# A decoder trunk on eight cores: buffers placed by the scheduler, an earlier first norm, and two-head products in 64-column halves

## The diff under test

- Buffers: a PSUM bank or pair, an F32 temporary and a `rstd` half become a `Buf`, given a place when the scheduler reaches its first operation. All eight banks are one pool.
- Cost model: a PE start after a gap costs more; PE results arrive 0.2 us later, others 0.13.
- Priorities: side stages come first on PE alone; on other engines the main stage does.
- Pooling: the first norm (`pool_norm`, squares in U) may start after the ninth of 22 up-projection steps. Window-16 sums go to GpSimd.
- Attention: the norm goes to U, Q and the outputs to `h`. Score products of the two 64-row halves alternate. Sums (`ones1`) and outputs are separate products of 64 columns, one half of the PSUM partitions for each head parity. All blocks of key head 0 come first, with Q chunks between them. The second norm's first half precedes the second half of the output projection.
- K is projected once (128 columns for both key heads) and copied by four activations.
- x: the first two pieces, in halves, go first; the weights wait for them; the last two pieces come during the first up projection.
- Last tile: the down projection runs over 512 tokens, then 170, with the final norm of the 512 recorded between.

```diff
+EARLY = 8
+DGROUPS = [(0, 6), (6, 11), (11, 17), (17, 22)]
...
+            for b in op.bufs:
+                if b.slot is None:
+                    p = place(b, s)
+                    b.slot = p[3]
...
-        pu = [psb(f"pu{i}", [128, 1024], F32) for i in range(3)]
-        pd = [psb(f"pd{i}", [128, 512], F32) for i in range(2)]
+        PS = psb("ps", [128, 4096], F32)
...
+        PRIO = {"main": (1, 0), "side": (0, 1), "early": (0, 2)}
...
+            dbuf = [(view(pAB[i]), i_pab(i)) for i in range(2)]
+            for g, chunks in ((0, (0, 1)), (1, (2, 3)), (3, (6,)), (2, (4, 5)), (3, (7,))):
+                for c in chunks:
+                    cur_, ck = sums("pool" if g == 3 else "dve", c)
+                    differ(c, cur_, ck)
...
+            for rows, ks, vb, mask in parts:
+                sc = P.buf("ps", 2)
+                pe([mmf(pv(sc, e * 512, e * 512 + n, 0, rows, same if full else hq), KT[64 * e:64 * e + 64, g, ks:ks + rows],
+                        h[64 * e:64 * e + 64, 4 * g:4 * g + 4, c0:c0 + nq], True, True) for e in range(2)],
+                   [max(n, 64)], [(("KT", g), ks, ks + rows)] + qr, [sc.iv()], 0.1)
...
+            def product(bf, st):
+                return [mmf(pv(bf, 0, n, 64 * e, 64 * e + 64), st(p[0], p[2]), fh(pbs[k], e * 512, e * 512 + n, 0, p[0]), k == 0, k == 1)
+                        for k, p in enumerate(parts) for e in range(2)]
+
+            db = P.buf("ps")
+            pe(product(db, lambda rows, vb: ones1[0:rows, :]), [max(n, 64)] * 2, pr + [KON], [db.iv()], 0.1)
...
+            ob = P.buf("ps")
+            pe(product(ob, lambda rows, vb: V[0:rows, vb * 128 + g * 64:vb * 128 + g * 64 + 64]), [max(n, 64)] * 2,
+               pr + [i_V(p[2]) for p in parts], [ob.iv()], 0.1)
...
+            for c in range(4):
+                q_chunk(c)
+            for i, q in enumerate(blocks):
+                unit(0, q)
+                if i < 4:
+                    q_chunk(4 + i)
...
+            norm2(l, m, (0,))
             for dc in range(8):
                 o_group(1, dc)
+            norm2(l, m, (1,))
...
+        for a, b in ((-HX, x0), (x0, 584)):
+            for i in range(2):
+                xd.append(dma("sp", x_sb[:, 4 * i:4 * i + 4, a + HX:b + HX], ...
...
                         if s[1] < N_A:
+                            stage("early", (marks[EARLY],))
+                            pool_norm(s[1], s[2])
+                            stage("side", (marks[-1],))
                             pool_mixer(s[1], s[2])
...
+                    ffn_down_last(l, m, cut, between)
+                    final_norm([(cut, e)])
```

More of the change, by code:

```diff
@@ L50, with __init__, iv, R @@
 class Op:
-    __slots__ = ("eng", "fns", "is_dma", "semkey", "waits", "signal", "count", "idx", "cost", "prio", "func", "nbytes", "lag")
+    __slots__ = ("eng", "fns", "is_dma", "semkey", "waits", "signal", "count", "idx", "cost", "prio", "func", "nbytes", "lag", "bufs")
+class Buf:
+    __slots__ = ("key", "cls", "size", "slot", "left", "pre", "free", "last", "end")
+    def __init__(self, key, cls, size):
+        self.key = key
+        self.cls = cls
+        self.size = size
+        self.slot = None
+        self.left = 0
+        self.pre = {}
+        self.free = 0.0
+        self.last = {}
+        self.end = 0.0
+    def iv(self, a=0, b=1 << 20):
+        return (self.key, a, b)
+def R(x):
+    return x() if callable(x) else x
 class Prog:
-    def __init__(self):
+    def __init__(self, pools):
         self.ops = []
         self.seg = {}
+        self.bufs = {}
+        self.pools = pools
+    def buf(self, cls, size=1):
+        b = Buf(("v", len(self.bufs)), cls, size)
+        self.bufs[b.key] = b
+        return b
     def _cut(self, buf, lo, hi):
@@ L103, in add @@
         op.lag = lag
+        op.bufs = []
         deps = set(a.idx for a in after)
+        for r in list(reads) + list(writes):
+            b = self.bufs.get(r[0])
+            if b is not None and b not in op.bufs:
+                op.bufs.append(b)
+                b.left += 1
         for r in reads:
@@ L138, in schedule, with place @@
         fin = [0.0] * n
+        start = [0.0] * n
         dma_free = 0.0
         table = None
+        cold = 0.0
         order = []
+        slots = {c: [(None, {}, 0.0)] * k for c, k in self.pools.items()}
+        def place(b, t):
+            sl = slots[b.cls]
+            best = None
+            for i in range(0, len(sl) - b.size + 1, b.size):
+                part = sl[i:i + b.size]
+                if any(p[0] is not None for p in part):
+                    continue
+                f = max(p[2] for p in part)
+                lone = b.cls == "ps" and b.size == 1 and sl[i ^ 1][0] is None
+                cand = (max(t, f), lone, f, i)
+                if best is None or cand < best:
+                    best = cand
+            return best
         for op in ops:
@@ L148, in schedule @@
             for e in ENG_NAMES:
-                lst = ready[e]
-                if not lst:
+                st = []
+                for i in ready[e]:
+                    t = max(free[e], rtime[i])
+                    for b in ops[i].bufs:
+                        if b.slot is not None:
+                            t = max(t, b.free)
+                        else:
+                            p = place(b, t)
+                            if p is None:
+                                t = None
+                                break
+                            t = max(t, p[0])
+                    if t is not None:
+                        st.append((t, i))
+                if not st:
                     continue
-                st = [(max(free[e], rtime[i]), i) for i in lst]
                 m0 = min(s for s, _ in st)
-                cand = [(ops[i].prio, i, s) for s, i in st if s <= m0 + EPSL]
-                p, i, s = min(cand)
+                p, i, s = min((ops[i].prio, i, s) for s, i in st if s <= m0 + EPSL)
                 if best is None or s < best[0]:
                     best = (s, e, i)
+            if best is None:
+                raise RuntimeError("no operation can start")
             s, e, i = best
             op = ops[i]
+            for b in op.bufs:
+                if b.slot is None:
+                    p = place(b, s)
+                    b.slot = p[3]
+                    b.free = p[2]
+                    for k in range(b.slot, b.slot + b.size):
+                        for g, (pos, d) in slots[b.cls][k][1].items():
+                            if g not in b.pre or b.pre[g][0] < pos:
+                                b.pre[g] = (pos, d)
+                        slots[b.cls][k] = (b, {}, 0.0)
+                for pos, d in b.pre.values():
+                    op.waits.add(d)
             ready[e].remove(i)
@@ L164, in schedule @@
                 table = op.func
+            if e == "pe":
+                if s - free[e] > 3.4:
+                    cold = 3.4
+                if cold > 0:
+                    d = min(cold, 2 * c)
+                    c += d / 2
+                    cold -= d
             end = s + c
@@ L170, in schedule @@
             fin[i] = end
+            start[i] = s
+            for b in op.bufs:
+                b.last[e] = (len(order), i)
+                b.end = max(b.end, end + (0.2 if e == "pe" else 0.13))
+                b.left -= 1
+                if b.left == 0:
+                    for k in range(b.slot, b.slot + b.size):
+                        slots[b.cls][k] = (None, b.last, b.end)
             order.append(i)
             for j in succ[i]:
-                t = end + (0.15 if ops[j].eng != e else 0.06) + ops[j].lag
+                t = end + ((0.2 if e == "pe" else 0.13) if ops[j].eng != e else 0.06) + ops[j].lag
                 if ops[j].eng == "pe" and e == "pe":
@@ L311, in host_prep @@
     wkv = f32("w_kv")
[L312 to L315, removed]
+    weights["w_kvl"] = np.ascontiguousarray(wkv.reshape(8, 128, 256).transpose(1, 0, 2)).reshape(128, 2048)
     in_maps = []
@@ L425, in i_pab, with i_hna @@
         def i_pab(i):
[L426 to L430, removed]
+            return iU(PO + i * 2 * hn1w, PO + (i + 1) * 2 * hn1w)
+        def i_hna(cs, a, b):
+            return [iU(c * HW + a, c * HW + b) for c in cs]
         def i_L(i):
@@ L439, in i_h, with same, pv, fv @@
             return [(("h", c), a, b) for c in cs]
[L441 to L448, removed]
+        def same(ap):
+            return ap
+        def pv(b, lo, hi, p0=0, p1=128, f=same):
+            return lambda: f(PS[p0:p1, b.slot * 512 + lo:b.slot * 512 + hi])
+        def fv(b, n, lo=0):
+            return lambda: FT[:, b.slot * FW + lo:b.slot * FW + n]
+        def fh(b, lo, hi, p0=0, p1=128, f=same):
+            return lambda: f(FTh[p0:p1, b.slot * 2 * FW + lo:b.slot * 2 * FW + hi])
+        def rv(b, n):
+            return lambda: RS[:, b.slot * (FW // 2):b.slot * (FW // 2) + n]
```

(149 more changed lines are left out.)

434 lines of the change are left out of this document (176 added, 258 removed).

## The program it belongs to

```python
for l in range(4):
    h = rmsnorm(x, norm1_g[l])
    if l < 2:                                   # trailing means over 2, 4, 8, 16 tokens
        x = x + pool_mixer(h, pool_w[l], pool_scale[l])
    else:                                       # 16 heads of 64, 2 key heads, window 128
        q = (h @ w_q[j] + b_q[j]).reshape(B, S, 16, 64)
        x = x + (swa_sink_attention(q, k_sh, v_sh, sinks[j]) @ w_o[j] + b_o[j])
    h = rmsnorm(x, norm2_g[l])
    u = h @ ffn_up[l]                           # 1024 -> 2 x 2816
    u = sum(conv_w[k] * shift(u, 2 - k) for k in range(3)) + conv_b
    x = x + (silu(gate(u)) * val(u)) @ ffn_down[l]
    if l == 1:
        k_sh, v_sh = split(rmsnorm(x, kv_norm_g) @ w_kv + b_kv)
return rmsnorm(x, final_g)
```

## Where the time went without the edit

| | before |
|---|---|
| time, median of 3 | 2680.35 us (2679.01 to 2693.79) |
| profiled execution: its own time | 2679.43 us |
| its span (slowest core) | 2677.9 us |
| TensorE (PE) busy | 2442.4 us, 91% |
| VectorE (DVE) busy | 1861.3 us, 70% |
| ScalarE (ACT) busy | 1180.4 us, 44% |
| GpSimd (POOL) busy | 674.0 us, 25% |
| mean granted TensorE clock, each core | 0.974 to 0.976 |
| chain that ended last | PE 83%, DVE 7%, ACT 4%, issue 3% |

### Its profile

How to read it: one execution, slowest core, us unless ns; L and a number is a source line. 1 busy time by engine, 2 the same in 40 slices (tenths; PEclk the granted TensorE clock), 3 DMA queues, 4 the chain that set the end, 5 groups by cost and what they waited for, 6 DMA issues and landing times.

```text
span 2677.9 us, 44280 instructions; the slowest of 8 cores (2673.4 to 2677.9 us)
## 1 busy us (share of the span) xinstructions
PE 2442.4 (91%) x15664; PEld 1506.8 (56%) x15664; DVE 1861.3 (70%) x2512; ACT 1180.4 (44%) x1392; POOL 674.0 (25%) x688
## 2 busy tenths in 40 slices
PE   1699999999999998999799989999998999999997
PEld 0365565655655664664366556556544655664664
DVE  3778777777777776756675767568476756857673
ACT  1352452542533533544454545435453554555451
POOL 0141340431422412410141024014102410420240
PEclk9999999999999998999899989999998999999998
DMA  7276675675765654654265457446634754783477
GB/s 193 45 106 96 96 117 87 96 110 84 111 103 83 110 96 79 103 96 71 47 115 100 74 89 125 88 76 114 105 54 79 118 96 72 117 142 67 68 122 123
DMA packets 68311, 259.32 MB, mean 97 GB/s; under 512 B 7168, under 2 KB 15616, under 8 KB 65024
## 3 DMA queue, kind: packets, MB, share of 16 engines
q0 software_dynamic: 56736, 238.45, 54.9%
q1 hardware_dynamic: 11360, 18.04, 3.0%
HBM read 486.49 MB, written 8.39 MB: 185 GB/s over the span
## 4 chain that ended last, share of the span: by engine, by line
PE 83%; DVE 7%; ACT 4%; issue 3%; DMA 1%; POOL 1%; DVEq 0%; ACTq 0%; SPq 0%; POOLq 0%
PE pu L469 63%; PE pd L469 21%; ACT ft L486 3%; DVE h L490 2%; DVE ft L490 2%; DVE U L497 1%; DMA x_sb<-xT 1%; DVE U L490 1%; ACT rstd L486 1%; POOL G L497 1%; DVE x_sb L490 1%; ACT U L486 1%; DVE x_sb L497 0%; DVEq L222 0%; DVE ft L497 0%
## 5 line engine op out<-in xcount | busy, mean ns | idle before, releaser
L469 PE MATMUL pu<-h,wr 128*128 128x342 bf16 (+6 forms) x8448 | 1291.7, 316 | 27.3 <-DVE h L490 11.4
L490 DVE SCALAR_TENSOR_TENSOR ft<-pu,vecs_sb,ft 128x732 f32<-128x732 f32 (+5 forms) x1056 | 1002.0, 953 | 288.3 <-ACT ft L486 143.4
L469 PEld LDWEIGHTS pu<-h,wr 128*128 128x128 bf16 x8448 | 827.5, 98 | 493.8 <-issue 49.3
L486 ACT ACTIVATE ft<-pu,vecs_sb 128x732 f32<-128x732 f32 (+5 forms) x528 | 496.1, 940 | 626.0 <-PE pu L469 626.0
L469 PE MATMUL pd<-G,wr 128*128 128x366 bf16 (+7 forms) x4224 | 664.5, 312 | 23.7 <-POOL G L497 13.2
L497 POOL TENSOR_TENSOR G<-ft 128x732 bf16<-128x732 f32 (+5 forms) x264 | 442.9, 1678 | 587.7 <-DVE ft L490 525.5
L469 PEld LDWEIGHTS pd<-G,wr 128*128 128x128 bf16 x4224 | 403.4, 97 | 274.8 <-issue 55.8
L486 ACT ACTIVATE ft<-x_sb 128x1464 bf16<-128x1464 f32 (+12 forms) x120 | 163.4, 1374 | 327.4 <-DVE x_sb L490 277.7
L506 POOL DMA_DIRECT2D wr<-w_up x264 | 152.3, 577 | 581.2 <-PE pu L469 342.2
L469 PE MATMUL pu<-U,sw 128*128 128x384 bf16 (+6 forms) x960 | 165.1, 331 | 54.2 <-DVE ptmp L497 34.8
L486 ACT ACTIVATE ft<-ft 128x732 f32<-128x732 f32 (+5 forms) x264 | 207.3, 785 | 1.2 <-DVE ft L490 0.8
(11 more groups left out here) (40 smaller groups left out, 916.5 us busy)
## 6 DMA issues: line engine op xcount, KB each, us to landing
wr<-w_up POOLq DMA_DIRECT2D x264, 512.0 KB, 5.8
wr<-w_down POOLq DMA_DIRECT2D x96, 704.0 KB, 7.7
sw<-w_q POOLq DMA_DIRECT2D x12, 1024.0 KB, 10.4
sw<-w_o POOLq DMA_DIRECT2D x12, 1024.0 KB, 9.8
x_sb<-xT SPq DMA_DIRECT2D x2, 2928.0 KB, 28.5
yT<-x_sb SPq DMA_DIRECT2D x24, 170.0 KB, 7.2
sw<-w_pool POOLq DMA_DIRECT2D x6, 512.0 KB, 8.1
x_sb<-xT SPq DMA_DIRECT2D x2, 1504.0 KB, 30.2
```

The source lines that it names most:

```text
L469: return lambda e: e.matmul(out, lhsT=lhsT, rhs=rhs, start=start, stop=stop)
L486: return padd("act", lambda e: e.activation(out=out, in_=in_, func=func, **kw), reads, writes, 0.19 + 0.08 * np_ + n * 0.000833, func=fam)
L490: return padd("dve", lambda e: e.scalar_tensor_tensor(out, in0, scalar, in1, op0, op1), reads, writes, 0.2 + n / 960.0)
```

## Timing with the edit

Run time went down by 7.1%.

The changed kernel takes 2495.56 us (median of 4, from 2492.77); its ratio to the kernel before is 0.929, 95% interval 0.925 to 0.933. The profiled execution took 2495.94 us at a span of 2494.2 us, against 2677.9 us before, so the trace shows 183.7 us of the gain. In some executions a die or a pair of cores shows a lower granted clock than the others and ends about 20 us or more later; times called undisturbed are of the other executions.

The account below looks back on a forecast made before the run. The matrix engine was taken to bound the kernel nearly everywhere, so only its idle time, low clock and own products could pay: 25 + 10 + 20 + 60 + 32 + 7 = 154 off 2680, predicting 2526 us, range 2460 to 2600.

Parts of the forecast that it names:

- Start: First two slices, some 87 us idle: loading x ahead of weights and moving the longest running sums to GpSimd returns 25 us.
- End: Last slice, about 20 us of idle: normalising 512 of 682 tokens while the rest is multiplied returns 10 us.
- Pooling: Pooling boundaries, each losing 6.6 us: a norm already done returns 4 us at each of five, 20 us.
- Attention: Six attention stretches, 89 us idle and 50 of low clock: free banks, spread Q chunks and a split norm return 60.
- Products: Attention's products: halves side by side cut scores from 63.8 to 32 us; 512 half-width products take the slots of now.
- K: K/V work: projecting K once instead of twice saves an estimated 7 us.
- The way to a slower kernel: Attention: serial halves and a fixed order that waits as before leave 2712 us; slower given 0.06.
- The first condition: Attention's products: halves run one after another, so 73.6 us double and the scores save nothing.
- the danger named second: Scheduling: the fixed order waits where the old did; with serial halves, 2712 us.

## Afterwards

### Why the prediction was right

The forecast was 2526 us (2460 to 2600) and the measured time 2495.56, with a ratio of 0.929 (0.925 to 0.933).

**The main cause of the gain.** In the kernel before, TensorE stood idle for 93 us, and ran part of the rest at the low clock, in the seven stretches between up projections that hold attention or K/V work. The main cause that the runs show is how long a bank is held: the two PSUM banks of a block's softmax sums and outputs stayed taken until the block's last multiplication on VectorE. The change gets out of that twice over: sums and outputs come from separate products, so that the sums' bank is free after the first add, and the scheduler takes any free bank. The stretches fell from 906.6 to 774.0 us, and the idle time in them to 7.2. What shows it is one run in which places and recorded order were as before, the products in halves, and the sums' bank alone was held until that multiplication: with no work added, the stretches went from 820.1 to 905.2 us and the profiled execution from 2582.7 to 2669.4. With the 128-column products put back at the same places and order, the stretches took 929.8, so the holding alone makes 85 of 110 us.

That the same holding makes the loss in the kernel before is read from its trace, not shown by a run on it, and it is not all of the loss there:

```profile
1253.74 1.18 PE L469 MATMUL pu<-ft,V 128*128 128x512 bf16 x4
...
1257.81 1.48 DVE L497 TENSOR_TENSOR U<-pu,U 64x512 bf16<-64x512 f32 x2 [0.22 <-ACT U L486]
1258.64 0.59 PE L469 MATMUL pu<-ft,V 128*128 128x512 bf16 x2 [3.72 <-DVE U L497]
1259.44 0.87 PE L469 MATMUL pu<-ft,V 128*128 128x512 bf16 x2 [0.21 <-DVE U L497]
```

In this timeline of the kernel before, the two multiplications of a block run one after the other from 1257.81 to 1259.29, and the next block's products start behind each, the first after 3.72 us of waiting. Waits ahead of such products make 23.8 us. Another 16.4 us on VectorE are the output projection waiting for what the multiplication writes, which a free bank doesn't remove by itself, and 33 us are the norms' mean squares waiting for ScalarE's squares. All three are nearly gone from these stretches in the changed kernel; which part of the change removed the 33 was not tried alone.

The Trainium skill says in Perfetto Trace Analysis, Optimization Strategy, that the same gap repeating on the engine that should be saturated can mean too little PSUM for the next tile. The trace agrees: where the bank is held, TensorE waits 20.9 us ahead of the sums, and without the hold it doesn't wait for that multiplication there.

**The parts replace each other.** With placement and order by the change, all products put back as before cost 33 us (2527 us); with halves, fixed places and the old order cost 87 (2582); both together cost 217 (2713). So there is no single price for "the products" or "the placement".

**Start, 25 us forecast.** The first up projection starts at 78.7 us instead of 101.4, which is 22.7; but it takes 123.0 us instead of 113.0, with 6.1 of idle and a clock of 0.96. Net 12.7, half of the forecast. The forecast priced the start of the work only; what prolongs that projection was not tried.

**End, 10 forecast.** 77.8 to 69.8 us: 8.

**Pooling, 20 forecast.** The four boundaries with pooling alone gave 10.3, and the up projections that now carry the early norm lost 4.6, 1.4 net for each; a fifth, which also holds the K/V work, went from 90.0 to 78.0 us and is counted with attention. Some 4 to 5 us of idle stay in each of the four. The step that a norm already done returns 4 us at each of five was too large by a factor of about three there.

**Attention, 60 of 139 forecast.** This is the step that was mis-sized, on the low side. The stretches lost 132.6 us and the up projections behind them 24.0: 156.6, against the 60 forecast here plus the 39 for the products and K. Idle time and low clock went almost entirely, where the forecast let less than half of them go. So the sum of 154 came near the measured 184 in part by luck: start, end and pooling gave 26 us of their 55, and attention with its products 58 more than its 99.

**Products, 32, and K, 7.** Halves do run side by side, as the 32 assumed, but scores fell from 63.8 to 43.8 us of busy time, 20 instead of 32: two products on the two halves take 0.39 us where two on one half took 0.60, not half. What that is worth in time no run shows: with one half's scores recorded first, the kernel took 21 us more, but the products still ran side by side (42.1 us busy). The 512 half-width products take 78.2 us where 256 whole ones took 73.6, near the forecast of no change. K once was not tried alone.

**The way to a slower kernel.** The first condition was halves that run one after another: they don't (four in 0.62 us). But fixed places and the old order with all of attention's products as before did end slower than the kernel before, at a ratio of 1.016, so the danger named second, an order that waits where the old one did, is the real one.

**Left open.** How much of the 75 us that placement alone costs comes from banks and how much from the temporaries; the effect of the priorities and cost model; and where the 18 to 21 us come from that the order of the score products costs.

### What to carry to other kernels

Look at how long a buffer is held, not only at how many there are: a bank that waits through a chain of add, logarithm, exponential and multiplication ties the matrix engine to that chain, at 85 us here (820 to 905 over seven stretches). Split a result so that the part needed first leaves its bank first, or let the place be chosen when the work is scheduled. Try such parts in pairs: undone one at a time they cost 33 us (products) and 87 (placement and order), together 217, and a test of one alone would have called the products unimportant. And check in the trace that an undone part is undone: one half's scores recorded first still ran side by side.

### What the runs showed of the hardware

**Half products run side by side.** In a timeline of the kernel after, four 512-column products of 64 columns, two for each half of the PSUM partitions, take 0.62 us together, and two score products on the two 64-row halves 0.39:

```profile
1189.87 0.39 PE L581 MATMUL ps<-h,KT 64*128 64x512 bf16 x2
...
1190.19 0.62 PE L581 MATMUL ps<-ft,ones_sb 128*64 128x512 bf16 x4
...
1190.64 0.60 PE L581 MATMUL ps<-ft,V 128*64 128x512 bf16 x4
```

Four whole ones took 1.04 us in the kernel before, and two score products of one half 0.60:

```profile
1265.59 0.60 PE L469 MATMUL pu<-U,KT 64*128 64x512 bf16 x2
1266.12 1.04 PE L469 MATMUL pu<-ft,V 128*128 128x512 bf16 x4
```

The Trainium skill states in TensorEngine Tiling (Array Packing), Key Properties, that different tiles can run matmuls in parallel. The trace agrees: 0.62 against 1.04 us for four. It doesn't take alternation in the program: with one half's two score products recorded before the other's, the four still took 0.61 us.

**An idle stretch costs the next one too.** The up projections behind the attention stretches were not changed, and gave 24 us. One of them before, then after:

```profile
1561.90:1668.00 106.10, 104.97 (x706) 69.57 (x707) 82.38 (x94) 55.46 (x65) 46.45 (x43) 0.98 0.68 113
```

```profile
1465.10:1567.40 102.30, 102.30 (x708) 68.80 (x706) 79.21 (x86) 56.67 (x65) 46.69 (x43) 1.00 0.69 118
```

The granted clock was 0.98 where the stretch ahead had idle time, and is 1.00 where it has none; with 1.1 us of idle that makes 3.8 us. The low clock lies at the head of this projection, in the kernel before:

```profile
1561.90:1567.00 5.10, 5.08 (x19) 2.77 (x20) 3.72 (x8) 0.00 (x0) 0.20 (x1) 0.52 0.74 140
1567.00:1572.00 5.00, 4.43 (x31) 2.75 (x29) 1.60 (x2) 2.31 (x3) 0.53 (x1) 1.00 0.01 3
```

The first 5.1 us ran at 0.52, nearly all at 1.2 GHz, and the rest at 1.00, 2.4 GHz, though TensorE was busy from the start. Over the seven, before, 7.7 us were idle and the busy time was 16.6 us more for the same matmuls.
